# The first expert retrieval in own and halo rounds, its first-table rows ahead and the halo value rows beside the own attention

## The chip, the cores and the metric

The program runs on all 8 cores of one Trainium2 chip. Each core computes 64 of the 512 tokens by itself; nothing is exchanged between cores. The metric is the device time of the slowest core in microseconds (us). Before the change the median of 3 runs was 877.42 us (875.73 to 878.03).

## The reference

Two layers, each a token mixer followed by a PEER retrieval, with a root-mean-square norm ahead of each part and plain residual sums:

```python
# layer 0: x += chunk_gmlp(rmsnorm(x));   layer 1: x += window_sink_attention(rmsnorm(x))
# after each mixer: x += peer_layer(rmsnorm(x))
q  = h @ w_query                                  # 8 heads x 2 halves x 128
s1, s2 = q[:, :, 0] . keys_1, q[:, :, 1] . keys_2 # 128 scores each
v1, i1 = top_k(s1, 16); v2, i2 = top_k(s2, 16)
top_s, idx = top 16 of v1[i] + v2[j]              # of 256 candidates
gate = softmax(top_s)
a = gelu(h . expert_u[idx]) * gate                # first table, rows of 1024 float32
out = sum over heads and k of a * expert_v[idx]   # second table, the value rows
```

The attention looks at the core's own 64 tokens and at the 64 before them (the halo), so a core also needs the result of layer 0 for its halo. Layer 1's retrieval is needed for the own tokens alone.

## The kernel before, in words

Tokens lie on the 128 partitions: own on 0 to 63, halo on 64 to 127. The program is raw engine code: each engine has its own instruction stream, in program order, and semaphores alone tie them together. The stages are the gMLP, the first retrieval, the attention, the second retrieval.

**First retrieval.** There are 8 rounds, one per head, of 16 choices each. A choice `g` is one gather of `u_table` rows (one row of 1024 float32 for each of the 128 partitions, 512 KB) and one gather of `v_table` rows. POOL issues both as indirect DMAs in `gathers` (L413 and L421): the value gather of choice g comes 4 choices behind the first-table gather, so they alternate. VectorE multiplies each first-table row with the normalised tokens and sums it (`retrieve`, L906); the tokens are the PSUM tile `mid`. Between two such dot products DVE does a piece of the routing of the next round (L799 to L859: top 16, candidates, indices). After 4 dots ScalarE takes the gelu (L590), DVE multiplies the gate in (L918), and ScalarE writes a 128x128 diagonal matrix per choice (L600). TensorE adds the value row into PSUM with two matmuls against that diagonal, one per half of the 1024 columns (`add_rows`, L1264). A first-table row stays in one of 8 ring buffers until its dot is done, a value row in one of 6 until it has been added; POOL waits in order for a free buffer.

**Between.** The sums are added to the tokens (L762), then `attention` runs: transposes (L1171), query projection (L1285), keys (L1293), head norms and rotation on DVE (L937 to L947), scores (L1328), values (L1293 again), softmax, output projection (L1353), residual (L985). SP, the queue of the plain loads, starts the attention's constants when all 128 dots are done, and the weights that are still missing (13 MB) when value row 126 has been added (L299, L307).

**Second retrieval.** Own tokens only: two heads share the partitions, own tokens of head A on 0 to 63 and of head B on 64 to 127. So there are 4 rounds of 16 choices, and the diagonal is 128x64; the two halves of the 1024 columns go to the two column halves of the array.

## Time and profile before

| | |
|---|---|
| median of 3 runs | 877.42 us |
| the profiled execution | 879.27 us |
| its span, slowest core (core 5) | 877.5 us |
| PE busy | 609.5 us (69%) |
| DVE busy | 498.1 us (57%) |
| POOL busy | 422.5 us (48%) |
| ACT busy | 218.8 us (25%) |
| moved by DMA | 270.78 MB, mean 309 GB/s |

The page's part 2 cuts the span in 40 slices of 21.9 us. Its last rows show that the DMA engines are busy in nearly every slice and that TensorE's granted clock stands at full in the first retrieval and near half in the second:

```profile
PEclk9999989979999999999999999999895667655556
DMA  9999968999999999999999999999959999999994
GB/s 263 333 339 338 330 224 296 327 266 330 324 321 330 320 323 317 319 325 320 328 320 320 318 315 330 327 325 275 347 185 304 328 318 323 295 317 315 329 311 167
```

In the rows further down, PE is the matmul, PEld its weight load; a float32 matmul leaves two records, so a value row added is four. A row of the chain or the timeline begins with its start and its length in us. In the windows view a stretch has its length, then for each engine busy time and count, the granted clock as a share of full speed, the DMA engines' busy share and GB/s.

### The profile page before, as it was taken

Reading aid. Unit: us, or ns where it says so; the run is one execution under the profiler, and the core shown is the slowest. Engines: PE = TensorE matmul, PEld = TensorE weight load, DVE = VectorE, ACT = ScalarE, POOL = GpSimd, SP = SyncE. Lnnn points to the kernel's source line nnn. Section 1 sums busy time; section 2 is a strip of 40 time slices with the busy share of each in tenths; the row PEclk is TensorE's granted clock in tenths of the full one; section 3 lists DMA queues with packets and bytes.
Section 4 is the critical chain, followed back from the end, with each engine's and each line's share of the span. In section 5 each row is a group of like instructions: output and inputs, shape, how many; then the busy total and the mean of one; then the engine's idle time right before and its main releaser. Section 6 shows DMA issues by size and latency. Waiting matters only on the chain.

```text
span 877.5 us, 7956 instructions; the slowest of 8 cores (867.8 to 877.5 us)
## 1 busy us (share of the span) xinstructions
PE 609.5 (69%) x2732; PEld 274.5 (31%) x2732; DVE 498.1 (57%) x1102; ACT 218.8 (25%) x448; POOL 422.5 (48%) x446
## 2 busy tenths in 40 slices
PE   4899999946667676676765666669973745445666
PEld 2457955623223232232422222225540210101111
DVE  5767899475554645656555564443366556454442
ACT  4656945122012021121201112012331211102100
POOL 7113740076555555565555655642027457545551
PEclk9999989979999999999999999999895667655556
DMA  9999968999999999999999999999959999999994
GB/s 263 333 339 338 330 224 296 327 266 330 324 321 330 320 323 317 319 325 320 328 320 320 318 315 330 327 325 275 347 185 304 328 318 323 295 317 315 329 311 167
DMA packets 62175, 270.78 MB, mean 309 GB/s; under 512 B 7250, under 2 KB 7506, under 8 KB 58168
## 3 DMA queue, kind: packets, MB, share of 16 engines
q0 software_dynamic: 55952, 203.02, 71.8%
q1 hardware_dynamic: 6184, 67.26, 22.9%
q8 instruction: 22, 0.36, 0.2%
q14 instruction: 17, 0.14, 0.1%
HBM read 269.73 MB, written 0.26 MB: 308 GB/s over the span
## 4 chain that ended last, share of the span: by engine, by line
DMA 59%; PE 24%; POOL 5%; DVE 5%; issue 4%; ACT 2%; SPq 0%; POOLq 0%; DVEq 0%; ACTq 0%
DMA arena<-in_v_table,arena 51%; PE acc L1264 8%; DMA arena<-in_u_table,arena 5%; PE acc L1134 4%; DMA raw<-in_stream 3%; POOL arena L421 3%; POOL arena L413 3%; PE mid L1069 2%; DVE wsp L663 1%; PE bank L1190 1%; PE bank L1083 1%; PE bank L1101 1%; ACT wsp L454 1%; PE bank L1353 1%; PE bank L1285 1%
## 5 line engine op out<-in xcount | busy, mean ns | idle before, releaser
L1264 PE MATMUL acc<-arena 128*128 128x512 f32 (+1 forms) x768 | 372.8, 751 | 232.6 <-DMA arena<-in_v_table,arena 196.1
L906 DVE SCALAR_TENSOR_TENSOR arena<-arena,mid 128x1024 f32<-128x1024 f32 x192 | 234.3, 1221 | 273.6 <-DMA arena<-in_u_table,arena 273.4
L421 POOL DMA_INDIRECT arena<-in_v_table,arena x192 | 181.1, 943 | 215.6 <-PE acc L1264 198.1
L1264 PEld LDWEIGHTS acc<-arena 128*128 128x128 f32 (+1 forms) x768 | 111.4, 195 | 479.8 <-issue 419.5
L413 POOL DMA_INDIRECT arena<-in_u_table,arena x192 | 181.9, 947 | 151.5 <-DVE arena L859 100.3
L590 ACT ACTIVATE arena<-arena 128x4 f32<-128x4 f32 x48 | 9.9, 207 | 517.4 <-DVE arena L906 517.4
L663 DVE TENSOR_TENSOR wsp<-raw,wsp 128x2048 bf16<-128x2048 f32 x36 | 85.7, 2412 | 20.2 <-ACT wsp L454 20.2
L454 ACT CAST wsp<-raw 128x2048 bf16<-128x2048 f32 x34 | 63.0, 1903 | 39.3 <-PE bank L1087 15.7
L600 ACT ACTIVATE arena<-ident,arena 128x128 f32<-128x128 f32 x128 | 40.9, 390 | 7.9 <-DVE arena L918 7.9
L1069 PE MATMUL mid<-wsp,arena 128*128 128x512 bf16 x144 | 36.7, 411 | 5.4 <-ACT arena L491 2.2
L1134 PE MATMUL acc<-wsp,arena 128*128 128x512 bf16 x144 | 33.2, 391 | 0.0
L1101 PE MATMUL bank<-arena,wsp 128*128 128x128 bf16 x576 | 33.0, 219 | 0.1
L1101 PEld LDWEIGHTS bank<-arena,wsp 128*128 128x128 bf16 x576 | 32.3, 98 | 1.0 <-issue 0.3
L1190 PEld LDWEIGHTS bank<-arena,raw 128*128 128x128 f32 x256 | 31.2, 201 | 3.4 <-issue 3.4
L1190 PE MATMUL bank<-arena,raw 128*128 128x128 f32 x256 | 31.7, 285 | 0.0
L1069 PEld LDWEIGHTS mid<-wsp,arena 128*128 128x128 bf16 x144 | 13.8, 102 | 26.4 <-issue 3.9
L386 POOL TENSOR_TENSOR arena<-arena,cols 128x384 f32<-128x384 f32 x8 | 13.9, 1738 | 16.5 <-issue 16.5
L1134 PEld LDWEIGHTS acc<-wsp,arena 128*128 128x128 bf16 x144 | 14.1, 100 | 19.0 <-issue 3.4
L918 DVE SCALAR_TENSOR_TENSOR arena<-arena,routing 128x4 f32<-128x4 f32 x48 | 10.8, 224 | 13.2 <-ACT arena L590 13.2
L600 ACT ACTIVATE arena<-twin,arena 128x64 f32<-128x64 f32 x64 | 17.0, 337 | 4.1 <-DVE arena L918 4.1
L1083 PE MATMUL bank<-wsp,arena 128*64 128x256 bf16 x288 | 17.5, 279 | 0.0
L1083 PEld LDWEIGHTS bank<-wsp,arena 128*64 128x64 bf16 x288 | 15.7, 113 | 1.8 <-issue 1.6
(228 smaller groups left out, 512.6 us busy)
## 6 DMA issues: line engine op xcount, KB each, us to landing
raw<-in_stream SPq DMA_DIRECT2D x25, 2048.0 KB, 18.2
wsp<-in_stream SPq DMA_DIRECT2D x4, 2048.0 KB, 14.6
arena<-in_u_table,arena POOLq DMA_INDIRECT x192, 17.1
arena<-in_v_table,arena POOLq DMA_INDIRECT x192, 16.8
raw<-in_stream SPq DMA_DIRECT2D x4, 512.0 KB, 8.9
wsp<-in_stream SPq DMA_DIRECT2D x2, 1024.0 KB, 9.7
xres<-in_x_main SPq DMA_DIRECT2D x1, 512.0 KB, 5.7
arena<-in_mix_main POOLq DMA_DIRECT2D x1, 512.0 KB, 12.8
```

The lines of the kernel that those rows point to most:

```text
L413: pool.indirect_dma_start(u_rows[g % U_RING], None, u_tables[layer], bass.IndirectOffsetOnAxis(ap=expert[:, r, k:k + 1], axis=0)) \
L421: pool.indirect_dma_start(v_rows[g % V_RING], None, v_tables[layer], bass.IndirectOffsetOnAxis(ap=expert[:, r, k:k + 1], axis=0)) \
L454: nc.scalar.copy(parts(c)[0][:, at], raw[c % RAW][:, at]).then_inc(hi_done, 1)
L600: nc.scalar.activation(diag[g % DIAGS][:, 0:m], same[:, 0:m], ACT.Copy, scale=dots[:, r, k:k + 1]).then_inc(sem("diag_ready" + n), 1)
L663: nc.vector.tensor_tensor(parts(c)[1][:, at], raw[c % RAW][:, at], parts(c)[0][:, at], ALU.subtract).then_inc(lo_done, 1)
L906: nc.vector.scalar_tensor_tensor(u_rows[g % U_RING], u_rows[g % U_RING], 1.0, mid[:, :], ALU.mult, ALU.mult, accum_out=dots[:, r, k:k + 1] ...
L1069: mm = nc.tensor.matmul(bank, hT[a_][:, k, :], w[b][:, k, :], start=i == 0 and k == 0, stop=False)
L1083: nc.tensor.matmul(bank_e[OWN * z:OWN * z + OWN, 0:256], heT[a_][:, k, :], w[b][:, k, 256 * z:256 * z + 256], start=first and k == 0 and i ...
L1101: mm = nc.tensor.matmul(bank[:, at], w[b][:, k, at], hT[a_][:, k, :], start=k == 0 and i == 0, stop=k == KT - 1 and i == 2)
L1134: mm = nc.tensor.matmul(accs[half], y_T[c % 2][a_][:, f, :], w[b][:, f, 512 * half:512 * half + 512], start=False, stop=c == NOUT - 1 and ...
L1190: mm = nc.tensor.matmul(bank[:, P * s:P * s + P], w[:, k, at:at + P], x_[:, k, :], start=k == 0, stop=k == KT - 1)
L1264: mm = nc.tensor.matmul(dst, weights, v_rows[g % V_RING][:, 512 * half:512 * half + 512], start=g == 0, stop=g == last)
```

## The change

The first retrieval takes the form of the second. A round is now one pair of heads for the own 64 tokens or one pair for the halo 64, 8 rounds in the order own, halo, halo, halo, halo, own, own, own. It gathers as many rows as before, 128 of each table. The value rows go in another order: the own rounds first, then the halo rounds. While the first 80 first-table rows are gathered, one value row goes out with every five; then one with each; and 4 own and all 64 halo value rows are left for the end, when no first-table row is left. The diagonals are 128x64, and the halo's tokens for the dots are copied to an SBUF tile (`gain_b`), where the own ones stay in PSUM (`mid`). The own half of the attention (transposes, query projection, own keys and values, rotation, the scores against own keys) is put between the halo value rows, on TensorE at fixed row numbers. After the last halo row only the halo's keys and values, its scores and what follows are left. The residual is put into PSUM by a matmul with the identity before the first value row (`begin_acc`).

The value ring grows from 6 to 14 buffers with two weight buffers that are free by then; in the second retrieval the value gather comes 8 choices behind, where it came 4. SP loads the attention's constants early (after 8 dots), the key and value weights whole ahead of the first retrieval, and 12.6 MB (6 chunks of 2 MB) after value row 126. Queries go through a row form and two transposes, as in the second retrieval, and all of them are done in the first 24 choices.

```diff
-U_RING, V_RING, DIAGS = 8, 6, 8
-ARENA = 18504
-ROUNDS = [PH, PH // 2]
+U_RING, V_RING, DIAGS = 8, 6, 16
+V_RINGS = V_RING + 8
+ARENA = 18848
+GROUP = PH // 2
+ROUNDS = [2 * GROUP, GROUP]
 PIECE = TOPK // 2
 WEIGHED = TOPK // 4
 AHEAD = 2
+BEHIND = 8
+OWN_ROWS = GROUP * TOPK
+OWN_TURNS, HALO_TURNS = [0, 5, 6, 7], [1, 2, 3, 4]
+HALO_AT, OWN_AT = 16, 80
...
+        def v_row(layer, v):
+            at = v % V_RINGS
+            if at < V_RING:
+                return v_rows[at]
+            at -= V_RING
+            i = ((D_Q0 + 1, D_Q0 + 2), (D_WO, D_WO + 1))[layer][at // 4]
+            return direct_place(i)[0][:, D * (at % 4):D * (at % 4 + 1)]
+        def v_before(layer, v):
+            return -(-(ROUNDS[0] * TOPK - v % V_RINGS) // V_RINGS) if layer else 0
+        def drawn(layer, v):
+            order = OWN_TURNS + HALO_TURNS if layer == 0 else range(GROUP)
+            return order[v // TOPK], v % TOPK
+        def value_due(v):
+            return WEIGHED + 5 * v if v < TOPK else OWN_AT + WEIGHED + v - TOPK
+        def group_of(r):
+            return int(r in HALO_TURNS)
...
-                sp.wait_ge(sem("dot_done0"), TOPK * PH)
+                sp.wait_ge(sem("dot_done0"), PIECE)
...
+            attention_constants()
+            sp.wait_ge(sem("q_mm"), PH)
+            sp.wait_ge(sem("score_mm"), PH)
+            sp.wait_ge(sem("row_added0"), TOPK * PH - 2)
+            for i in (D_WO, D_WO + 1, D_Q1, D_Q1 + 1, D_Q1 + 3, D_Q1 + 2):
+                dst, loaded, _n = direct_place(i)
+                if i == D_Q1 + 3:
+                    sp.wait_ge(sem("q_proj"), 2)
+                elif i == D_Q1 + 2:
+                    sp.wait_ge(sem("kv_mm"), 4)
+                sp.dma_start(dst[:, :], stream[NSPLIT + i]).then_inc(loaded, 16)
...
-                def gather_v(r, k):
-                    g = r * TOPK + k
-                    if g >= V_RING:
-                        pool.wait_ge(sem("row_added" + n), g - V_RING + 1)
-                    pool.indirect_dma_start(v_rows[g % V_RING], None, v_tables[layer],
+                def gather_v(v):
+                    r, k = drawn(layer, v)
+                    if v >= V_RINGS:
+                        pool.wait_ge(sem("row_added" + n), v - V_RINGS + 1)
+                    elif layer == 0 and v in (V_RING, V_RING + 4):
+                        pool.wait_ge(sem("q_mm"), PH)
+                    pool.indirect_dma_start(v_row(layer, v), None, v_tables[layer],
                                             bass.IndirectOffsetOnAxis(ap=expert[:, r, k:k + 1], axis=0)) \
-                        .then_inc(sem(f"v_loaded{g % V_RING}"), 16)
-                for at in range(TOPK * rounds + WEIGHED):
-                    if at < TOPK * rounds:
-                        gather_u(at // TOPK, at % TOPK)
-                    if at >= WEIGHED:
-                        gather_v((at - WEIGHED) // TOPK, (at - WEIGHED) % TOPK)
+                        .then_inc(sem(f"v_loaded{v % V_RINGS}"), 16)
+                v = 0
+                for at in range(TOPK * rounds):
+                    if layer == 0 and at == 2 * TOPK:
+                        rotation_tables()
+                    gather_u(at // TOPK, at % TOPK)
+                    while v < OWN_ROWS and (value_due(v) if layer == 0 else v + BEHIND) <= at:
+                        gather_v(v)
+                        v += 1
+                for later in range(v, TOPK * rounds):
+                    gather_v(later)
...
+            def halo_mid():
+                act.wait_ge(sem("mid_ready"), 4)
+                for half in range(2):
+                    nc.scalar.copy(gain_b[:, 512 * half:512 * half + 512], pb[4 + half][:, :]).then_inc(sem("halo_mid"), 1)
...
+                    if layer or not group_of(r):
+                        first = TOPK * (r if layer else OWN_TURNS.index(r)) + k0
+                        for v in range(first, first + WEIGHED):
+                            diagonal(v)
+                    if i + AHEAD < rounds:
+                        query(layer, i + AHEAD)
+                if layer == 0:
+                    for v in range(OWN_ROWS, 2 * OWN_ROWS):
+                        diagonal(v)
+                        own_attention(v)
...
+                    x_ = gain_b[:, :] if layer == 0 and group_of(r) else mid[:, :]
                     for k in range(TOPK):
                         g = r * TOPK + k
                         before = (ROUNDS[0] * TOPK // U_RING) * layer
+                        if layer == 0 and g == 0:
+                            dve.wait_ge(sem("mid_ready"), 2)
+                        elif layer == 0 and g == HALO_AT:
+                            dve.wait_ge(sem("halo_mid"), 2)
                         dve.wait_ge(sem(f"u_loaded{g % U_RING}"), 16 * (before + g // U_RING + 1))
-                        nc.vector.scalar_tensor_tensor(u_rows[g % U_RING], u_rows[g % U_RING], 1.0, mid[:, :], ALU.mult, ALU.mult,
+                        nc.vector.scalar_tensor_tensor(u_rows[g % U_RING], u_rows[g % U_RING], 1.0, x_, ALU.mult, ALU.mult,
...
+            def own_attention():
+                dve.wait_ge(sem("row_added0"), OWN_ROWS)
+                dve.wait_ge(sem("q_rows_tr"), PH)
+                nc.vector.tensor_copy(x1c, accs[0]).then_inc(sem("x1_own"), 1)
+                folded_transposed("x1o", 2, 0)
...
+            def attention():
+                dve.wait_ge(sem("peer_out0"), 1)
+                nc.vector.tensor_copy(x1h, accs[1]).then_inc(sem("x1_halo"), 1)
+                folded_transposed("x1h", 2, 1)
...
+            def begin_acc():
+                for g in range(2):
+                    for half in range(2):
+                        rows_, at = slice(OWN * g, OWN * g + OWN), slice(OWN * half, OWN * half + OWN)
+                        nc.tensor.matmul(accs[g][at, :], ident[rows_, rows_], xres[rows_, 512 * half:512 * half + 512],
+                                         start=True, stop=False).then_inc(sem("acc_begun"), 1)
+            def twin_mid(g, banks):
+                rows_ = slice(OWN * g, OWN * g + OWN)
+                for half in range(2):
+                    nc.tensor.matmul(banks[half], twin[rows_, :], xres[rows_, 512 * half:512 * half + 512],
+                                     start=True, stop=True).then_inc(sem("mid_ready"), 1)
...
+                for v in range(last + 1):
+                    later_query(layer, v)
+                    pe.wait_ge(sem("diag_ready" + n), v + 1)
+                    pe.wait_ge(sem(f"v_loaded{v % V_RINGS}"), 16 * (v_before(layer, v) + v // V_RINGS + 1))
+                    acc_ = accs[0 if layer else v // OWN_ROWS]
                     for half in range(2):
-                        at = slice(OWN * half, OWN * half + OWN)
-                        dst, weights = (accs[half], diag[g % DIAGS][:, :]) if layer == 0 else \
-                            (accs[0][at, :], diag[g % DIAGS][:, 0:OWN])
-                        mm = nc.tensor.matmul(dst, weights, v_rows[g % V_RING][:, 512 * half:512 * half + 512],
-                                              start=g == 0, stop=g == last)
-                        if g == last and (half or layer == 0):
-                            mm.then_inc(sem("peer_out" + n), 1)
-                    if g < last:
-                        mm.then_inc(sem("row_added" + n), 1)
-            def attention():
-                transpose_rows("x1_ready", "x1")
-                pe.wait_ge(sem("attn_ss"), 1)
-                nc.tensor.matmul(mids[0][:, 0:1], twin[0:OWN, :], ss[0:OWN, 3:4], start=True, stop=True) \
-                    .then_inc(sem("attn_twin"), 1)
-                x_ = xT.rearrange("p (k t) -> p k t", k=KT)
-                for i in range(2):
-                    wait_direct(D_Q + i)
-                for h, bank in enumerate((pb[7], pb[5])):
+                        mm = nc.tensor.matmul(acc_[OWN * half:OWN * half + OWN, :], diag[v % DIAGS],
+                                              v_row(layer, v)[:, 512 * half:512 * half + 512],
+                                              start=layer == 1 and v == 0, stop=v in (OWN_ROWS - 1, last))
+                    mm.then_inc(sem("row_added" + n if v < last else "peer_out" + n), 1)
+                    if layer == 0:
+                        own_attention(v)
...
+            def own_attention(v):
+                x_, kv = x1T[:, 0, :, :, :], direct(D_KV, 256)
+                if v == 66:
+                    folded_transposed("x1_own", x1c, "x1o")
+                    pe.wait_ge(sem("ss_ready"), 2)
+                    nc.tensor.matmul(pb[5][:, 0:1], twin[:, :], ss[:, 6:7], start=True, stop=True).then_inc(sem("ss_twin"), 1)
+                elif v in (70, 72):
+                    h = (v - 70) // 2
+                    if h == 0:
+                        pe.wait_ge(sem("x1o_T"), 1)
+                        for i in range(2):
+                            wait_direct(D_Q + i)
+                    else:
+                        pe.wait_ge(sem("attn_root"), 1)
                     for k in range(KT):
                         for z in range(2):
+                            mm = nc.tensor.matmul(pb[4 + h][OWN * z:OWN * z + OWN, 0:256], x_[:, k % 4, k // 4, :],
                                                   direct(D_Q + z, 512)[:, k, 256 * h:256 * h + 256],
                                                   start=k == 0, stop=k == KT - 1)
                     mm.then_inc(sem("q_proj"), 1)
+                elif v == 74:
+                    wait_direct(D_KV)
+                    keys_or_values(accs[0][0:OWN, 0:256], x_, kv)
...
+            def attention():
+                x_, kv = x1T[:, 1, :, :, :], direct(D_KV, 256)
+                folded_transposed("x1_halo", x1h, "x1h")
+                pe.wait_ge(sem("ss_ready"), 3)
+                nc.tensor.matmul(pb[5][:, 256:257], twin[:, :], ss[:, 7:8], start=True, stop=True).then_inc(sem("ss_twin"), 1)
+                pe.wait_ge(sem("x1h_T"), 1)
+                for k in range(KT):
+                    for z in range(2):
+                        mm = nc.tensor.matmul(pb[6][OWN * z:OWN * z + OWN, 0:2 * HD], x_[:, k % 4, k // 4, :],
+                                              kv[:, k, 2 * HD * z:2 * HD * z + 2 * HD], start=k == 0, stop=k == KT - 1)
+                mm.then_inc(sem("kv_mm"), 1)
+                keys_or_values(accs[1][OWN:P, 0:256], x_, kv, KT)
```

POOL's gathers at the start of the first retrieval, before; `in_u_table` is the first table, `in_v_table` the value table, and the rows after these alternate on to the end:

```order
L388 TENSOR_TENSOR arena<-arena 128x384
L413 DMA arena<-in_u_table,arena 128x1024 x5
L421 DMA arena<-in_v_table,arena 128x1024
L413 DMA arena<-in_u_table,arena 128x1024
L421 DMA arena<-in_v_table,arena 128x1024
```

Now, some 25 first-table gathers into it, where the rotation tables (L457, 12 small products) stand among them:

```order
L469 DMA arena<-in_u_table,arena 128x1024 x5
L479 DMA arena<-in_v_table,arena 128x1024
L469 DMA arena<-in_u_table,arena 128x1024 x2
L457 TENSOR_TENSOR arena<-arena 128x32 x12
L469 DMA arena<-in_u_table,arena 128x1024 x3
L479 DMA raw<-in_v_table,arena 128x1024
```

Five first-table gathers now stand between two value gathers, where one stood; `raw` are the weight buffers that joined the ring. POOL at the end of the first retrieval now, from the last first-table gather to the second retrieval:

```order
L469 DMA arena<-in_u_table,arena 128x1024
L479 DMA arena<-in_v_table,arena 128x1024 x3
L479 DMA raw<-in_v_table,arena 128x1024 x8
L479 DMA arena<-in_v_table,arena 128x1024 x6
L479 DMA raw<-in_v_table,arena 128x1024 x8
L479 DMA arena<-in_v_table,arena 128x1024 x6
```

The value gathers run on alone there, 69 in a row after the last first-table gather (the first of them is number 59). TensorE at the end of the first retrieval before: the value rows (L1264), then the whole attention up to the scores:

```order
L1264 MATMUL acc<-arena 128x512 x88
L1171 MATMUL bank<-ident,xres 128x128 x8
L1274 MATMUL mid<-small,twin 128x1
L1285 MATMUL bank<-wsp,arena 64x256 x32
L1293 MATMUL bank<-wsp,arena 128x256 x8
L1305 MATMUL mid<-arena,ones 64x512 x4
L1309 MATMUL bank<-bias_row,ones 64x512 x2
L1314 MATMUL bank<-ident,arena 128x128 x4
L1319 MATMUL bank<-ident,arena 128x128 x2
L1328 MATMUL mid<-arena 64x128 x16
```

And now, from value row 64 on (L1402 are value rows; L1432 the query projection, L1411 own keys, own values follow two rows later):

```order
L1299 MATMUL bank<-ident,arena 128x128 x4
L1421 MATMUL bank<-small,twin 128x1
L1402 MATMUL acc<-raw,arena 64x512 x6
L1402 MATMUL acc<-arena 64x512 x2
L1432 MATMUL bank<-wsp,arena 64x256 x16
L1402 MATMUL acc<-arena 64x512 x4
L1432 MATMUL bank<-wsp,arena 64x256 x16
L1402 MATMUL acc<-arena 64x512 x4
L1411 MATMUL acc<-wsp,arena 64x256 x8
```

The two halves of the query projection, the keys and the values stand between pairs of halo value rows instead of behind the last one.

## Rows read from the trace of the kernel before

**Rows 1.** The page's part 4, second line: the chain's shares by line.

```profile
DMA arena<-in_v_table,arena 51%; PE acc L1264 8%; DMA arena<-in_u_table,arena 5%; PE acc L1134 4%; DMA raw<-in_stream 3%; POOL arena L421 3%; POOL arena L413 3%; PE mid L1069 2%; DVE wsp L663 1%; PE bank L1190 1%; PE bank L1083 1%; PE bank L1101 1%; ACT wsp L454 1%; PE bank L1353 1%; PE bank L1285 1%
```

**Rows 2.** Windows of the first retrieval and its tail (columns: section on the profile).

```profile
190.00:590.00 400.00, 269.09 (x672) 108.63 (x672) 215.79 (x552) 67.53 (x187) 229.62 (x243) 0.96 0.99 323
...
592.00:600.00 8.00, 7.36 (x17) 2.98 (x17) 1.12 (x3) 1.49 (x5) 0.00 (x0) 1.00 0.81 231
```

**Rows 3.** Chain, 160 to 176 us: start, length, what.

```profile
163.38 3.82 PE bank L1190 x32
...
167.66 0.73 PE bank L1217 x4
...
175.42 4.70 DMA arena<-in_u_table,arena
```

**Rows 4.** Timeline: end of the squares (ACT); the last value gather (POOL).

```profile
163.64 0.19 ACT L536 ACTIVATION_READ_ACCUMULATOR junk<-xres 128x1 f32 x1
...
590.09 0.94 POOL L421 DMA_INDIRECT arena<-in_v_table,arena  x1 [2.52 <-PE acc L1264]
```

**Rows 5.** DMA issues, 590 to 652 us: count, us to landing.

```profile
arena<-in_v_table,arena POOLq DMA_INDIRECT x1, 9.8
```

**Rows 6.** DVE's groups, 190 to 590 us: busy, mean ns, idle before, releaser.

```profile
L906 DVE SCALAR_TENSOR_TENSOR arena<-arena,mid 128x1024 f32<-128x1024 f32 x123 | 150.2, 1221 | 172.9 <-DMA arena<-in_u_table,arena 172.7
...
L918 DVE SCALAR_TENSOR_TENSOR arena<-arena,routing 128x4 f32<-128x4 f32 x30 | 6.7, 225 | 8.2 <-ACT arena L590 8.2
```

**Rows 7.** Chain from the last value rows to the second retrieval.

```profile
593.04 8.93 PE acc L1264 x20
...
604.30 7.06 PE bank L1285 x64
611.36 3.67 PE bank L1293 x16
...
618.24 0.70 PE bank L1319 x2
...
621.37 5.17 PE acc L1293 x16
...
629.55 7.10 PE bank L1353 x32
636.68 0.70 DVE xres L985
...
638.92 3.70 PE bank L1200 x32
...
643.97 0.73 PE bank L1217 x4
...
651.06 4.69 DMA arena<-in_u_table,arena
```

**Rows 8.** Windows of the weight loads between the retrievals.

```profile
600.00:640.00 40.00, 35.90 (x225) 21.68 (x226) 17.07 (x49) 14.55 (x40) 5.55 (x10) 0.91 0.99 330
```

**Rows 9.** Windows of the second retrieval: middle, a part, its end.

```profile
680.00:850.00 170.00, 96.33 (x246) 20.66 (x244) 85.91 (x211) 24.91 (x75) 94.38 (x100) 0.58 0.99 317
...
800.00:820.00 20.00, 12.26 (x26) 1.95 (x24) 9.64 (x19) 5.50 (x14) 11.65 (x13) 0.50 0.99 317
...
856.00:868.00 12.00, 7.85 (x18) 1.29 (x16) 5.14 (x9) 0.47 (x3) 2.83 (x3) 0.50 0.76 261
868.00:874.00 6.00, 5.47 (x20) 1.46 (x16) 0.47 (x1) 0.80 (x4) 0.00 (x0) 0.82 0.05 22
```

**Rows 10.** Timeline at the end: the last sum and what waited for it.

```profile
867.36 6.13 PE L1264 MATMUL acc<-arena 128*64 128x512 f32 x20 [0.56 <-DMA arena<-in_v_table,arena]
...
873.53 0.69 DVE L1013 TENSOR_TENSOR xres<-xres,acc 128x512 f32<-128x512 f32 x1 [5.83 <-PE acc L1264]
```

**Rows 11.** Timeline at 194 us: a DVE instruction beside a gather's issue.

```profile
193.78 0.94 POOL L421 DMA_INDIRECT arena<-in_v_table,arena  x1 [0.27 <-issue]
...
194.06 0.42 DVE L851 TENSOR_TENSOR junk<-routing,iota 128x256 f32<-128x256 f32 x1
```

More of the change, by code:

```diff
@@ L80, in build @@
         cols = sb("cols", [P, NCOLS])
-        bias_row = sb("bias_row", [1, D])
+        wide = sb("wide", [P, D])
+        bias_row = wide[0:1, :]
         gain_b = sb("gain_b", [P, D])
@@ L280, in _ @@
                     sp.dma_start(spread_row[:, :], b_s).then_inc(sem("bs_loaded"), 16)
-            for i in range(NDIRECT):
+            for i in range(RAW + WSP):
                 dst, loaded, _n = direct_place(i)
@@ new lines, in _ @@
+            own, both = slice(0, OWN), slice(0, P)
+            q_at, k_at = slice(0, SLOTS * HD), slice(SLOTS * HD, QK_HEADS * HD)
+            def own_attention():
[3 more added lines that the diff above has]
+                folded_transposed("x1o", 2, 0)
+                dve.wait_ge(sem("attn_root"), 1)
+                link(nc.vector.reciprocal(rstd[:, 6:7], root[:, 6:7]))
+                dve.wait_ge(sem("attn_loaded"), 16 * 6)
+                for h in range(2):
@@ new lines, in own_attention @@
+                turn(qkv, t_c, t_s, turned, both, q_at, 0)
+                turn(qkv, t_c, t_s, turned, own, k_at, 1)
+                dve.wait_ge(sem("heads_squared"), 1)
+                nc.vector.tensor_reduce(head_ss[:, 0:SLOTS], squares[:, q_at].rearrange("p (h d) -> p h d", d=HD),
+                                        AX_X, ALU.add)
+                nc.vector.tensor_reduce(head_ss[own, SLOTS:QK_HEADS],
+                                        squares[own, k_at].rearrange("p (h d) -> p h d", d=HD), AX_X, ALU.add) \
+                    .then_inc(sem("head_ss"), 1)
@@ new lines, in own_attention @@
+                dve.wait_ge(sem("head_root"), 1)
+                nc.vector.reciprocal(head_rs[:, 0:SLOTS], head_rt[:, 0:SLOTS])
+                link(nc.vector.reciprocal(head_rs[own, SLOTS:QK_HEADS], head_rt[own, SLOTS:QK_HEADS]))
+                for rows_, w, heads in ((both, q_at, slice(0, SLOTS)), (own, k_at, slice(SLOTS, QK_HEADS))):
+                    n = heads.stop - heads.start
+                    t = turned[rows_, w].rearrange("p (h d) -> p h d", d=HD)
+                    last = nc.vector.tensor_tensor(
+                        t, t, head_rs[rows_, heads].unsqueeze(2).broadcast_to([rows_.stop - rows_.start, n, HD]), ALU.mult)
```

596 lines of the change are left out of this document (303 added, 293 removed).

## The prediction

> **What bounds the kernel now.** I read the chain of waits by line first: the landing of rows holds over half of the span, 51% on value rows and 5% on first-table rows [rows 1]. Next the windows. Between 190 and 590 us the DMA engines are 0.99 busy and move 323 GB/s, while DVE has 216 of 400 us to do and PE 269 [rows 2]. In the second retrieval it is 317 GB/s at 0.99 [rows 9]. So both retrievals are bound by bytes, at 524,288 B / 323 GB/s = 1.623 us a row in the first and 1.654 in the second. Then the chain around them. The first gather of the first retrieval is issued at 175.42 and lands after 4.70 us [rows 3]; the last value gather is issued at 590.09 [rows 4] and lands 9.8 us later [rows 5], at 599.9. From there to the first gather of the second retrieval at 651.06 only attention, residual and query are on the chain [rows 7], and the weight loads beside them run at 330 GB/s [rows 8]. The first retrieval's rows alone would end at 175.42 + 4.70 + 255 x 1.623 = 594.0, so 5.9 us are lost; of these 8 x (1 - 231/323) = 2.3 at the tail, where the rate falls to 231 GB/s [rows 2], and 3.6 earlier. The profiled execution took 879.27 us, 1.85 above the median of the runs; I add up against the execution and take the difference off the median.
>
> **The change, part by part.** The bytes of the rows do not change, so the middle of the first retrieval can gain nothing; what can change is its start, its holes and the stretch behind it.
>
> Start. The x0 matmul on the squares stands ahead of query 0; PE now waits for ACT's squares, which end at 163.64 + 0.19 [rows 4], where the query began at 163.38 [rows 3]: with the matmul about +0.6. The query in row form with two transposes took 638.92 to 643.97 = 5.05 us in the second retrieval [rows 7], against 163.38 to 167.66 = 4.28 now [rows 3]: +0.8. First gather at 176.8.
>
> DMA work inside. 1.25 MB of constants move into the stretch: at 323 GB/s 3.9 us, or 0 if they fill holes; I take 3.9, since the engines are 0.99 busy. Half of the key and value weights, 1 MB, come ahead of it; they delay the first rows by 0 to 3.2 us, taken 1.6. The early loss of 3.6 I keep (0 to 3.6). The tail's 2.3 go: 14 value buffers hold the stream open. Last landing so far: 176.8 + 4.7 + 413.9 + 3.9 + 1.6 + 3.6 = 604.5.
>
> DVE in the first 80 choices. Before, one choice came each 3.25 us; now five first-table rows come with one value row, 1.2 x 1.623 = 1.95 us a choice. DVE has 215.79/123 = 1.75 us of work a choice, dots (1.22) and routing together, and waits 8.2/123 = 0.07 for ACT's gelu [rows 2, 6]: 1.82. So DVE is 93% full there and DMA still leads, by 0.13 us a choice. Jitter will cost something; bounds 0 to 10 us (0.13 lost to 0.12 behind, each over 80 choices), taken 1.5, since the 8 buffers cover 8 dots' delay. The halo dots read an SBUF tile instead of PSUM; I leave them at 1.22.
>
> PE in the last 64 rows. A 64-wide row is two matmuls. At full clock a matmul of that width costs 7.10/16 = 0.444 us (L1353) [rows 7], so 0.89 a row; at half clock the second retrieval shows 12.26 us for 6.5 rows, 1.89 [rows 9]. The rows land every 1.623. The own attention put between them is, from the same steps now: query 7.06/2, keys 3.67, values 5.17, scores and transposes near 2 [rows 7], some 14 to 22 us with both transposes and waits. At full clock 64 x 0.89 + 22 = 79 us against 104 of arrivals: hidden. At half clock not. Y is 0 to 8 us; taken 0.5, since PE loses nothing at full clock and the ring covers 14 x 1.623 = 23 us. Last landing 604.5 + 1.5 + 0.5 = 606.5.
>
> On that clock the rows show two things: PE busy 269 of 400 us held 0.96 [rows 2], and 57% busy held 0.50 to 0.58 in the second retrieval, yet five rows on end brought 0.82 [rows 9]. The Trainium skill, "TensorE: Matmul & The Clock Gate", section "HAM oscillation — how this bites in real kernels", says that an engine whose work has waits in it starts each piece cold, which speaks against this change; by it the sum would be that of the second rival.
>
> Behind the last row. Now 51.2 us pass from 599.9 to 651.06. After: last row's sum 1.5 (1.1 to 2.0); copy, transposes, gains 604.30 - 601.97 = 2.3; halo keys, 32 records at 7.06/64 = 3.5; halo values ahead of the key's transpose 3.7 (8 matmuls at 3.67/8), with the rotation beside them; the transposes with their copy 0.8; scores and copies 1.7: 13.5 us, where 599.9 to 621.37 = 21.5 passed. Unchanged: softmax and the sum over values, 621.37 to 629.55, 8.2; output projection 7.10; residual, query and routing 636.68 to 651.06, 14.4 [rows 7]. One more us for a PE that may be at half clock: 44.2 (41 to 47). The weights cannot be late: 12.6 MB at 330 GB/s [rows 8] are 38 us, less than 44, and the output weights come first. First gather of the second retrieval at 606.5 + 44.2 = 650.7, against 651.06: -0.4.
>
> So the stretch behind wins 7.0 and the tail 2.3, and start (1.4), constants (3.9), weights (1.6) and pace (2.0) take 8.9 of them back.
>
> Second retrieval. Its value rows come 8 behind and the ring has 14 places. At the end before, POOL waits for PE and the rate falls to 261 GB/s at 0.76 busy from 856 to 868 [rows 9]; that hole closes. Rows alone are 4.7 + 127 x 1.654 = 214.8; I take 215.3 from first gather to last landing, where it was some 868.5 - 651.06 = 217.4: -2.1. The sum's end at 873.53 [rows 10] was 5.0 behind the landing. With 8 rows landing 1.654 apart at 1.89 a row PE is 7 x 0.24 + 1.9 = 3.5 behind: -1.5. It would be nothing if PE's clock stayed down and rows bunched (0 to -3).
>
> Sum: -0.4 - 2.1 - 1.5 = -4.0 us; 877.42 - 4.0 = **873.4 us**. The bounds added in their likely mix give 867 to 879 for this case alone.
>
> **Rivals.** First, slower: DVE becomes the bound of the first 80 choices. It decides from 2.01 us a choice, where 80 x (2.01 - 1.95) repays the 4.0 won. At 2.1 us it costs 12 us, some 10 more than counted: 883 to 884; at 2.3, 28, about 900. For it: 93% load, and ACT copies all queries in the first 24 choices, so a gelu may stand behind them and DVE behind the gelu; against it: the gelu's wait is 0.27 us in each of 30 now [rows 6], and DVE's busy time is measured.
>
> Second, slower: PE meets the halo rows cold. If half of the phase runs at half clock, 64 x 1.39 + 33 = 122 us against 104: +18, about 891; all of it cold 64 x 1.89 + 44 = 165, 38 beyond arrivals and ring. For it: 0.50 in the second retrieval at the same form; against it: there rows come every 3.3 us, and here every 1.62, so a cold PE is never idle, and back-to-back rows brought 0.82 [rows 9].
>
> Third, much slower: an SBUF operand makes the halo dots wait for POOL's gathers. If each of 64 dots also waited for its 1.2 issues of 0.94 us, a choice costs 1.82 + 1.13 = 2.95, 64 x 1.0 = +64, 937. Against it: a sum of DVE with two SBUF inputs took its usual 0.42 us inside such an issue (193.78 to 194.72) [rows 11]. The Trainium skill, "SBUF — State Buffer", section "Who interferes with whom", states that a DVE instruction with two SBUF inputs contends with a GpSimd instruction that reads SBUF, as a gather reads its row numbers; the row just named does not show it.
>
> Fourth, better: the constants, pace and weights hide and the early loss goes too, 1.5 + 0.5 + 1.6 + 3.6 = 7.2, and 3.2 with the gap at 41: about 863.
>
> Fifth, the change only repays itself: the gap stays near 48 because the halo's chain is as long as the whole attention's, 877.
>
> **How the numbers follow.** The forecast 0.60; DVE 0.15, PE 0.08, the SBUF operand 0.03, the better case 0.10, repaid 0.04. 0.3% is 2.6 us, about what a measurement of this kernel tells from no change; so faster is below 874.8, slower above 880.0. The forecast's own spread puts 0.40 of its 0.60 faster, 0.16 within, 0.04 slower; with the better case faster is 0.50. Same: 0.16 + 0.04, and 0.02 of a mild DVE case: 0.22. Slower: 0.28. The range 862 to 887 leaves out the cold PE, the far DVE case, the third rival, and a little below: about 0.2.
>
> **What would show it.** After: DMA at 0.99 and 323 GB/s from 190 to 500 us, with DVE near 93% busy; if instead DMA falls under 0.95 there and DVE is over 97% busy, the first rival holds. In the last 64 rows PE's granted clock above 0.8 and each value row waiting for its landing; rows that wait for PE mean the second. Halo dots at 1.22 us; 2 us means the third. From last landing to the second retrieval's first gather 44 us, no hole before the last landing, and last landing to last sum 3.5 us. The forecast is wrong if the first gather of the second retrieval comes later than 654, or earlier than 646.

## The result: slower, 884.63 us against 877.42

The changed kernel took 884.63 us (median of 5 runs, 883.29 to 910.31; the 910.31 had one die's cores at a lower clock, 0.66 to 0.67 against 0.71 to 0.73 on the other, and is left out of the ratio); its ratio to the kernel before is 1.0099, 95% interval 1.0063 to 1.0135. Run again in a later set it was 1.0040 (1.0006 to 1.0073). So it is slower, by 0.4% in one set and 1% in the other, where 873.4 us was forecast. The sign that the prediction named for being wrong came too: the first gather of the second retrieval, wanted between 646 and 654 us, starts at 666.50 on the slowest core, and at 655.9 on the mean of the cores.

Part 2 of the page of the profiled execution (core 2, span 882.9 us), 22.1 us a slice:

```profile
PEclk9899979987875555556555669999987755655658
DMA  9999969999969989999999999899886999999995
GB/s 283 332 336 308 317 194 293 320 307 288 320 221 302 308 301 305 285 328 326 323 346 326 330 333 313 262 316 376 268 341 216 333 331 327 329 330 326 318 348 198
```

Slice 12 (243 to 265 us) has 221 GB/s and slices 13 to 17 have 285 to 308, where the kernel before had 317 to 330. The windows, with the columns of [rows 2]; [rows 2] is the first retrieval before:

```profile
230.00:350.00 120.00, 38.85 (x142) 14.09 (x142) 103.55 (x293) 14.17 (x33) 99.50 (x78) 0.57 0.89 292
400.00:500.00 100.00, 53.00 (x116) 8.79 (x116) 46.01 (x108) 15.25 (x47) 54.51 (x59) 0.57 0.99 331
540.00:580.00 40.00, 39.13 (x216) 20.02 (x212) 7.26 (x17) 11.51 (x35) 21.87 (x23) 1.00 0.84 282
...
670.00:870.00 200.00, 108.14 (x276) 22.23 (x274) 109.06 (x272) 30.41 (x96) 118.20 (x125) 0.60 0.99 331
```

Two stretches fall below the 323 GB/s of before: the halo dots (230 to 350) and the own attention's pieces (540 to 580). DVE is only 86% busy in the first, so DVE does not fill it. POOL comes closer: its groups on the same core, 214 to 350 us (busy, mean ns | idle before, releasers), answering to the gathers of [rows 4] at 0.94 us:

```profile
L469 POOL DMA_INDIRECT arena<-in_u_table,arena x60 | 81.1, 1352 | 27.9 <-issue 15.4 <-DVE arena L1003 11.9 <-DVE arena L951 0.6
L479 POOL DMA_INDIRECT raw<-in_v_table,arena x8 | 12.6, 1572 | 2.4 <-issue 2.4
L479 POOL DMA_INDIRECT arena<-in_v_table,arena x4 | 6.5, 1616 | 1.2 <-issue 1.2
L457 POOL TENSOR_TENSOR arena<-arena 128x32 f32<-128x32 f32 x12 | 5.7, 505 | 0.0
```

A gather's issue takes 1.35 to 1.6 us on the mean of a group, and POOL waits for a buffer (L1003) in only 11.9 of 136 us. So POOL looks like the new bound, which the first experiment tests. The timeline shows why its issues are long. L1003 is a halo dot, both inputs in SBUF:

```profile
262.75 0.94 POOL L469 DMA_INDIRECT arena<-in_u_table,arena  x1 [0.30 <-issue]
263.45 1.23 DVE L1003 SCALAR_TENSOR_TENSOR arena<-arena,gain_b 128x1024 f32<-128x1024 f32 x1 [1.40 <-DMA arena<-in_u_table,arena]
263.99 1.50 POOL L469 DMA_INDIRECT arena<-in_u_table,arena  x1 [0.30 <-issue]
...
272.73 1.22 DVE L1003 SCALAR_TENSOR_TENSOR arena<-arena,gain_b 128x1024 f32<-128x1024 f32 x1
272.86 1.91 POOL L469 DMA_INDIRECT arena<-in_u_table,arena  x1 [0.31 <-issue]
```

The gather begun at 272.86, 0.13 us into a dot that ends at 273.95, ends at 274.77, 0.82 us after the dot; that of 263.99 ends 0.81 us after its dot. The one begun at 262.75, ahead of the dot, takes its usual 0.94. So an issue that begins inside such a dot is held until the dot ends, and the dot keeps its 1.22 us. Over the eight cores 465 gathers begin inside a halo dot and take 1.51 us on the mean; 115 have a halo dot begin inside them, and take 0.945 us, the dot 1.22. The Trainium skill, "SBUF — State Buffer", section "Who interferes with whom", says that a DVE instruction with two SBUF inputs contends with a GpSimd instruction that reads SBUF, and that the order of issue decides who blocks; the trace agrees where the gather comes second, but a dot that comes second, as at 263.45, is not lengthened.

By stage, mean of the eight cores of the profiled executions (us; first gather, last value row added, first gather of the second retrieval and last row added, from each core's timeline):

```
                            before  changed  again  forecast of the difference
first gather at              177.5   180.3   179.1   +1.4
to the last value row added  425.7   434.5   436.5   +4.6
to the second retrieval       49.3    41.1    41.8   -6.4
second retrieval, to its end 216.3   213.0   215.0   -3.6
end                          868.8   868.8   872.4   -4.0
```

The prediction cuts its sum at the last landing, +5.2 and -7.0; the table cuts at the last row's sum, which ends 2.07 us after the landing before and was forecast at 1.5, so 0.6 us moves from one row to the other. Cores differ from run to run, so one execution's slowest core says little: in the set with the changed kernel run again, the mean span of the cores over the compared runs was 869.4 us before and 875.3 changed, +5.9.

### The profile page after: what moved, and what is told of

Read it like the earlier page. It is cut to its first block and busy times, and to the rows that moved or that the text cites. A ratio compares the mean times of both kernels' runs of the same rounds, so it can differ in the third digit from the quotient of the medians.

```text
span 882.9 us, 8212 instructions; the slowest of 8 cores (863.9 to 882.9 us)
## 1 busy us (share of the span) xinstructions
PE 550.7 (62%) x2842; PEld 220.9 (25%) x2851; DVE 495.0 (56%) x1105; ACT 220.3 (25%) x463; POOL 457.2 (52%) x448
## 5 line engine op out<-in xcount | busy, mean ns | idle before, releaser
L469 POOL DMA_INDIRECT arena<-in_u_table,arena x192 | 208.6, 1086 | 245.3 <-DVE arena L951 115.3
L1402 PE MATMUL acc<-raw,arena 128*64 128x512 f32 x424 | 163.6, 861 | 157.5 <-DMA raw<-in_v_table,arena 147.6
L1003 DVE SCALAR_TENSOR_TENSOR arena<-arena,mid 128x1024 f32<-128x1024 f32 x128 | 156.2, 1220 | 173.9 <-DMA arena<-in_u_table,arena 173.6
L1402 PE MATMUL acc<-arena 128*64 128x512 f32 x344 | 127.3, 834 | 100.1 <-DMA arena<-in_v_table,arena 97.8
L479 POOL DMA_INDIRECT raw<-in_v_table,arena x106 | 106.0, 1000 | 42.3 <-issue 24.1
L479 POOL DMA_INDIRECT arena<-in_v_table,arena x86 | 84.8, 986 | 41.1 <-issue 21.3
L1402 PEld LDWEIGHTS acc<-raw,arena 128*64 128x64 f32 x424 | 31.8, 173 | 278.2 <-issue 238.2
L1003 DVE SCALAR_TENSOR_TENSOR arena<-arena,gain_b 128x1024 f32<-128x1024 f32 x64 | 77.2, 1220 | 6.2 <-DMA arena<-in_u_table,arena 5.7
L1402 PEld LDWEIGHTS acc<-arena 128*64 128x64 f32 x344 | 26.1, 170 | 195.6 <-issue 156.8
L666 ACT ACTIVATE arena<-twin,arena 128x64 f32<-128x64 f32 x192 | 54.7, 338 | 67.3 <-PE acc L1402 59.0
L1324 PE MATMUL bank<-raw,arena 128*64 128x256 f32 x320 | 44.7, 442 | 1.2 <-ACT gain_b L651 0.8
```

The source lines that it names most:

```text
L469: pool.indirect_dma_start(u_rows[g % U_RING], None, u_tables[layer], bass.IndirectOffsetOnAxis(ap=expert[:, r, k:k + 1], axis=0)) \
L479: pool.indirect_dma_start(v_row(layer, v), None, v_tables[layer], bass.IndirectOffsetOnAxis(ap=expert[:, r, k:k + 1], axis=0)) \
L666: nc.scalar.activation(diag[v % DIAGS], twin[:, 0:OWN], ACT.Copy, scale=dots[:, r, k:k + 1]).then_inc(sem("diag_ready" + n), 1)
L1003: nc.vector.scalar_tensor_tensor(u_rows[g % U_RING], u_rows[g % U_RING], 1.0, x_, ALU.mult, ALU.mult, accum_out=dots[:, r, k:k + 1]).then_ ...
L1324: mm = nc.tensor.matmul(bank[OWN * z:OWN * z + OWN, 0:256], x_, w[:, k, 256 * z:256 * z + 256], start=k == 0, stop=k == KT - 1)
L1402: mm = nc.tensor.matmul(acc_[OWN * half:OWN * half + OWN, :], diag[v % DIAGS], v_row(layer, v)[:, 512 * half:512 * half + 512], start=laye ...
```

## The experiments

**Is it the operand?** The halo dots read PSUM; half of the tokens are then the wrong ones, so the output is not the reference's.

```diff
-                    x_ = gain_b[:, :] if layer == 0 and group_of(r) else mid[:, :]
+                    x_ = mid[:, :]
```

> The 64 halo dots read the PSUM tile mid (the own tokens) instead of the SBUF tile; the halo's dots are so computed with the wrong tokens, and nothing else differs. Theory A, blocked issue: a gather that POOL issues while a dot with two SBUF inputs runs is held until the dot ends, so gathers in the halo rounds took 1.35 to 1.6 us instead of 0.94 and POOL became the bound of the first 80 choices. It expects gathers of 0.94 us everywhere, 320 GB/s or more from 230 to 350 us (259 to 311 on the slowest core of the changed kernel), the time from the first gather to the last value row down by 5 to 8 us on the mean of the cores (434.5), and a median of 874 to 879. Rival B, pace of DVE: DVE's dots and routing fill these choices whatever their operand, so gathers get shorter but DMA stays under 310 GB/s there and the time moves by less than 2 us (883 to 886).

Measured: 876.10 us, 0.9919 (0.9884 to 0.9954) of the kernel before; the changed kernel's is 1.0040 to 1.0099. First gather to last row 427.1. POOL from 230 to 350 us and the windows on its slowest core:

```profile
L469 POOL DMA_INDIRECT arena<-in_u_table,arena x60 | 56.7, 944 | 48.1 <-DVE arena L1003 32.3 <-issue 15.7
...
L457 POOL TENSOR_TENSOR arena<-arena 128x32 f32<-128x32 f32 x12 | 2.6, 248 | 0.0
```
```profile
230.00:260.00 30.00, 16.59 (x90) 7.40 (x88) 26.30 (x70) 5.37 (x12) 19.59 (x31) 0.73 0.99 328
260.00:350.00 90.00, 23.04 (x52) 5.75 (x50) 80.94 (x223) 10.15 (x22) 50.03 (x54) 0.52 0.99 322
```

Gathers are back at 0.944 us, POOL waits for buffers again, and DMA has 0.99 with DVE at 88 to 90%. Theory A holds; DVE's pace (rival B) costs nearly nothing. The rate on the mean of the cores, beside the first execution of the changed kernel, tells where the price lies: from 230 to 260 us it rises from 280 to 324 GB/s, from 260 to 290 from 301 to 323, from 290 to 350 from 315 to 323, an estimate of 4.1, 2.0 and 1.5 us by these numbers. The mean span of the cores is 3.2 us below the kernel before in that set, close to the 4.0 forecast without the held issues; by the slowest core the gain is larger, about 7 us by the ratio.

**Does the operand cost by itself?** In the kernel before, all first-retrieval dots read SBUF:

```diff
-                    src, gain = xres[:, :], acc[:, :]
+                    src, gain, dst = xres[:, :], acc[:, :], gain_b[:, :]
```

> The kernel before, with the normalised tokens of the first retrieval written to an SBUF tile, so that all 128 dots have two SBUF inputs; first-table and value gathers alternate as ever. Theory A: issues that fall into a dot are held to its end here too, so the mean gather of the first retrieval goes from 0.94 to 1.2 us or more. POOL then needs 2 x (1.2 + 0.3) = 3.0 us of the 3.25 that two rows take, so the time should hardly move: 877 to 880. If blocked issues cost DMA time by themselves, whatever the order of the rows, it is 885 or more. If gathers stay at 0.94 us, the operand is not the cause at all.

Measured: 0.9988 (0.9952 to 1.0024); first gather to last row 424.3. POOL from 230 to 350 us:

```profile
L413 POOL DMA_INDIRECT arena<-in_u_table,arena x38 | 42.4, 1115 | 11.6 <-issue 11.0 <-DVE arena L859 0.6
L421 POOL DMA_INDIRECT arena<-in_v_table,arena x38 | 41.0, 1080 | 24.6 <-PE acc L1265 19.1 <-issue 5.5
```

Gathers are longer here too (1.08 to 1.12 us), but POOL still waits 19 us for TensorE: with one dot to two gathers the holding is hidden, as 2 x (1.1 + 0.3) = 2.8 us of POOL fit into the 3.25 us of a choice. In the changed kernel a choice has 1.2 gathers and was to take 1.95 us; at their mean of 1.39 us (100.2 us for the 72 gathers above) they need 1.2 x (1.39 + 0.3) = 2.03, which does not fit.

**What makes the hole at 243 to 265?** The rotation tables (L457), 5.7 us of POOL in the middle of the held gathers, moved from choice 32 to 96, and the changed kernel beside it:

> The changed kernel itself once more, on the chip of this set, so that the mends below have it beside them. Expected 1.000 to 1.012 of the kernel before, gathers of 1.3 us or more in the halo rounds, and the slowest core 6 to 10 us behind the mean of the cores.

> The changed kernel with the 12 small products of the rotation tables, 5.7 us of POOL and their issue, moved from choice 32 to choice 96, behind the halo rounds. Theory A with a break: where held gathers have let the rows in flight run out, a break of POOL costs its full length, and this break is why the loss sits between 230 and 290 us (291 GB/s on the mean of the cores, 315 after it). It expects 305 GB/s or more there and 3 to 6 us less from first gather to last row than the changed kernel. If the held gathers alone make the loss, the stretch stays at 290 to 300 GB/s and the time within 1.5 us.

Measured: 0.9992 (0.9961 to 1.0022) against 1.0040 (1.0006 to 1.0073). First the changed kernel again, then the tables later, each on its slowest core:

```profile
230.00:260.00 30.00, 14.80 (x84) 6.48 (x80) 26.98 (x70) 5.37 (x12) 23.90 (x27) 0.78 0.87 292
260.00:350.00 90.00, 21.32 (x48) 5.70 (x48) 80.01 (x224) 10.15 (x22) 75.84 (x53) 0.50 0.99 315
```
```profile
230.00:260.00 30.00, 16.47 (x92) 7.58 (x90) 26.98 (x75) 5.37 (x12) 21.50 (x19) 0.78 1.00 336
260.00:350.00 90.00, 22.84 (x52) 5.69 (x48) 81.58 (x224) 10.26 (x23) 72.84 (x55) 0.50 0.98 320
```

The hole goes, and first gather to last row falls from 436.5 to 432.8; the rate from 290 to 350 us stays at 312 GB/s (313 in the changed kernel; means of the cores). In the run on PSUM the break stood at the same choice and cost nothing: POOL had time to spare, and the products took 2.6 us, not 5.7. So the break costs because the held gathers leave POOL nothing to spare, and of the price some 4 us are the break's.

**The clump on TensorE.** The own attention's pieces further apart, in the changed kernel and with the halo tokens of rounds 2 to 4 in PSUM banks 4 and 5:

```diff
-                elif v in (70, 72):
+                elif v in (70, 76):
...
```

> The own attention's pieces on TensorE are put further apart: the query halves behind rows 70 and 76, own keys 82, own values 88, the transposes 106, the own scores 118 (70, 72, 74, 76, 92, 110 before), ScalarE's pieces with them. Theory C, clumped pieces: four pieces of 3.4 to 3.7 us within 8 rows put PE behind the arrivals, the ring fills and the DMA share falls to 0.79 to 0.92 between 540 and 580. It expects PE never more than some 4 rows behind, a DMA share of 0.97 or more in the whole halo phase, first gather to last row shorter by 2 to 5 us, and a median of 880 to 883. Rival, hidden clump: the ring's 14 buffers cover it and the late pieces push the end out; within 1 us of the changed kernel or slower.

> Two mends of the changed kernel, whole computation: the halo tokens of halo rounds 2 to 4 are put by TensorE into the two PSUM banks that the queries leave free, so that only the first 16 halo dots read SBUF; and the own attention's pieces stand apart as in the run that spreads them. Theories A and C together expect gathers of 0.94 us in choices 32 to 79, no hole at 540 to 580, first gather to last row 425 to 428 on the mean of the cores, and a median of 869 to 875. If the cores' spread comes from the blocked issues, the slowest core is again within 5 us of the mean; if it comes from the deeper value ring, it stays 8 to 10 us above it and the median is 877 or more.

Measured: 1.0027 (0.9999 to 1.0054) and 0.9994 (0.9952 to 1.0037), with medians of 885.46 and 884.31 us: both missed what was expected of their times. The share between 530 and 560 us rose, on the mean of the cores, from 0.92 to 0.99, but first gather to last row was 437.5 and 434.7: the filled hole did not come back. In both, the own scores had moved to row 118. A third run with the scores left at 110 is below; it gained nothing either. In the second kernel only the first 16 halo dots read SBUF, and the rotation tables still stand among them: 274 GB/s (mean of the cores) are left from 230 to 260 us, while 260 to 350 is back at 318 to 325. The two kernels differ only in where the dots of halo rounds 2 to 4 read their tokens, so these cost 437.5 - 434.7 = 2.8 us. By difference, the rest of the price lies in the first halo round and the break beside it.

**Versions without SBUF operands.** Two own rounds first, so that the queries have left banks 4 and 5 when the halo dots begin; one value row with every three first-table rows:

```diff
-OWN_TURNS, HALO_TURNS = [0, 5, 6, 7], [1, 2, 3, 4]
+OWN_TURNS, HALO_TURNS = [0, 1, 6, 7], [2, 3, 4, 5]
...
-                    x_ = gain_b[:, :] if layer == 0 and group_of(r) else mid[:, :]
+                    x_ = pair[:, :] if layer == 0 and group_of(r) else mid[:, :]
```

> A whole kernel without SBUF operands in the dots: two own rounds come first (own 0 and 1, then the four halo rounds, then own 6 and 7), one value row goes out with every three first-table rows instead of five, and the halo tokens stay in the two PSUM banks that the queries have left by then; diagonals are written a little later so that their ring of 16 does not block. Theory A, blocked issues: gathers of 0.94 us throughout, DMA share 0.98 or more from 230 to 350 us, first gather to last row 424 to 428 on the mean of the cores, 0.985 to 0.993 of the kernel before, and 1.2 to 2.2% faster than the changed kernel in this set. Rival, the order itself (first-table rows ahead and 69 value rows alone at the end) costs the time, whatever the operand: within 0.5% of the changed kernel.

> The kernel of e7_own_first_psum with the own attention's pieces on TensorE behind rows 70, 75, 79, 84 and 102 (70, 72, 74, 76 and 92), the own scores still behind row 110. Theory C, clump: the DMA share of 0.92 to 0.94 between 530 and 560 us becomes 0.99, worth 2 to 3 us, so 0.981 to 0.990 of the kernel before. Rival, hidden: rows in flight cover it and the two are within 1 us of each other.

Measured: 0.9983 (0.9947 to 1.0018), and with the pieces apart 1.0011 (0.9977 to 1.0046). First gather to last row 429.8 and 431.6, where 424 to 428 was expected of the first: neither came as expected. Gathers were at 0.95 us, but one row of the first shows a new stop, on value row 6 (PE L1319 is the query whose weights lie in that place):

```profile
236.75 0.94 POOL L481 DMA_INDIRECT raw<-in_v_table,arena  x1 [8.58 <-PE bank L1319]
```

The other way keeps the changed kernel's order and rewrites `mid` twice; in this kernel and all that follow the rotation tables stand at choice 96:

```diff
...
+                if layer == 0 and v == 1:
+                    pe.wait_ge(sem("dot_done0"), HALO_AT)
+                    twin_mid(1, mids)
+                if layer == 0 and v == TOPK - 2:
+                    pe.wait_ge(sem("dot_done0"), OWN_AT)
+                    twin_mid(0, mids)
...
```

> A whole kernel in the changed kernel's order of rows, with every dot on PSUM: TensorE writes the halo tokens over mid when the 16 own dots are done, and the own tokens again when the 80th dot is done; queries 4 to 7 come behind the first rewriting, and the rotation tables stand at choice 96. DVE waits some 2 us at each rewriting. Theory A, gathers held by dots that read two SBUF tiles, is the whole loss of the changed kernel: gathers 0.94 us, first gather to last row 426 to 430 on the mean of the cores (427 with the wrong tokens in PSUM, 434.5 to 436.5 in the changed kernel), 0.991 to 0.997 of the kernel before. If the operand alone had not been the cause, it stays at 1.000 to 1.008.

> The kernel of e7_own_first_psum with its first value rows later (row v at choice 16 + 2.5 v instead of 8 + 3 v) and the rotation tables at choice 96. There POOL stood 7 to 9 us ahead of value row 6 for the last query, whose weights lie where that row goes, and the rate fell to 300 GB/s between 230 and 260 us. If that stop is the rest of its loss: 320 GB/s or more there, first gather to last row 426 to 428 (429.8), and 0.992 to 0.997 of the kernel before (0.998). If rows in flight covered the stop: as e7_own_first_psum, 0.996 to 1.000.

Measured: 1.0074 (1.0045 to 1.0103), a miss, and 0.9967 (0.9945 to 0.9988). The miss has the same stop, here 9.23 us:

```profile
261.63 0.95 POOL L479 DMA_INDIRECT raw<-in_v_table,arena  x1 [9.23 <-PE bank L1319]
```

It ran at 262 and 291 GB/s from 230 to 260 and 260 to 290 us and at 326 from 290 to 350 (means of the cores). Two more kernels: the rewritten one with its value rows placed around that stop (below), and the one of 0.9967 with its first six value rows earlier:

```diff
-            return WEIGHED + 5 * v if v < TOPK else ...
+            return WEIGHED + 6 * v if v < V_RING else 14 + 9 * v // 2 if v < TOPK else ...
```

> The kernel of e13_mid_rewritten with its value rows 6 to 15 later (choice 14 + 4.5 v, rows 0 to 5 at 4 + 6 v). There POOL stood 9 us ahead of row 6, whose place holds the weights of a query that the rewriting had pushed back, and the rate fell to 262 and 291 GB/s between 230 and 290 us, while 290 to 350, where the halo dots run on PSUM, had 326 instead of 313 to 315. If that stop is what ate the gain, this has 315 GB/s or more from 230 to 290, first gather to last row 427 to 431, and 0.992 to 0.999 of the kernel before. If the order of rows itself costs the time, it stays above 1.003.

> The kernel of e10_own_first_later with its first six value rows earlier (choice 4 + 5 v; rows 6 to 31 at 16 + 2.5 v as there). In that kernel no value row goes out in the first 16 choices, so a choice asks 1.62 us of DMA where DVE needs 1.82, and the rate is 299 to 304 GB/s from 200 to 260 us. If that is DVE's pace, 310 GB/s or more there, 1 to 3 us less from first gather to last row, and 0.993 to 0.996 of the kernel before (0.9967). If not, unchanged.

Measured: 0.9971 (0.9950 to 0.9992) and 0.9954 (0.9934 to 0.9975): both whole kernels beat the kernel before, by 0.3 and 0.5%, the second with 876.53 us against 881.53 on that chip. The first keeps the changed kernel's order of rounds and moves only its first 16 value rows, so the order of rounds was not the cause. Its first gather to last row is 428.7 us, against 432.8 with the tables moved alone; by the ratios (0.9971 and 0.9992) these two are not told apart. Its first-table gathers from 230 to 350 us and a window of it, then two windows of the second, each on its slowest core:

```profile
L469 POOL DMA_INDIRECT arena<-in_u_table,arena x61 | 57.7, 946 | 44.8 <-DVE arena L1000 32.4 <-issue 12.4
...
260.00:350.00 90.00, 28.54 (x70) 8.61 (x70) 78.77 (x213) 12.20 (x26) 54.45 (x58) 0.58 1.00 323
```
```profile
230.00:260.00 30.00, 20.89 (x102) 8.85 (x102) 25.63 (x68) 7.71 (x20) 18.49 (x20) 0.78 1.00 335
260.00:350.00 90.00, 25.32 (x76) 8.13 (x76) 72.65 (x204) 12.15 (x31) 52.86 (x56) 0.58 1.00 326
```

In the second the rate from 230 to 260 us rose as expected (304 to 324 GB/s on the mean of the cores; 305 from 200 to 230), but first gather to last row did not fall (429.6 after 429.4), and its ratio lies within the interval of the kernel it mends.

## Why the prediction was wrong

**The step that failed** is "The halo dots read an SBUF tile instead of PSUM; I leave them at 1.22". They stayed at 1.22; what they hold up is POOL's gathers, and no term of the sum asked whether POOL could issue a gather every 1.62 us. At 0.94 + 0.3 it can; at 1.39 + 0.3, the mean of the held stretch, it can't. The price, by the mean span of the cores, is 5.9 + 3.2 = 9.1 us (the changed kernel against the dots on PSUM, each against the kernel before in its set), or 7.4 to 9.4 by first gather to last row. That is the held gathers and the break of the rotation tables together. The two sides come from two chips, and the run on PSUM computes with wrong tokens; the whole kernel nearest to it, 0.9971, has other value rows too.

**The third rival** had the two engines and the operand right and the sides wrong: it let the dot wait for the gather and came to 937. The row put against it could not decide: in [rows 11] the DVE instruction begins 0.28 us after the gather, and an issue that has begun is not held (262.75 above). What mattered was a gather that begins inside the DVE instruction. The kernel before has no long dot with two SBUF inputs in the first retrieval, but it has short routing instructions with two, and its trace shows the holding there, on the same core:

```profile
373.23 0.42 DVE L857 TENSOR_TENSOR junk<-junk,routing 128x256 f32<-128x256 f32 x1
...
373.42 1.05 POOL L413 DMA_INDIRECT arena<-in_u_table,arena  x1 [0.27 <-issue]
```

This gather ends 0.82 us after the instruction, as behind the halo dots. Read ahead of the run, this row would have spoken for the rival, with the gather as the one that waits.

**DVE in the first 80 choices**: right as far as the run on PSUM shows it. There DVE is 90% busy from 260 to 350 us and DMA has 0.99; the first rival did not come. (Its threshold is off by a little: 80 x (2.01 - 1.95) is 4.8 us and not 4.0.)

**PE in the last rows**: the second rival did not come as told. The granted clock was 0.50 to 0.57 ahead of the halo rows and 1.00 from 540 to 580, and back-to-back rows took 0.91 us each, 27 records or 6.75 rows in 6.17 us:

```profile
558.86 6.17 PE L1402 MATMUL acc<-raw,arena 128*64 128x512 f32 x27
```

But the sum took the own pieces as spread over 104 us, and four of them stand within 8 rows: PE is 39.1 of 40 us busy and the DMA share is 0.84 on that core. What this costs stays open: with the pieces apart the hole is gone and the last row is no earlier, in the changed kernel (437.5 against 436.5) and in the one with two own rounds first (431.6 against 429.8).

**Start**: +1.4 forecast, +2.8 and +1.6 measured. **Constants, weights, early loss and pace**: with the dots on PSUM first gather to last row grows by 1.4 us (427.1 against 425.7) where 4.6 was forecast, so some 3 us of these terms did not come; which of them, no run tells. The fourth rival, which names the constants as hidden, leaves their 3.9 us out of its 7.2.

**Behind the last row**: 41.1 us from the last row's sum, against 49.3 and [rows 7]; 8.2 won where 6.4 was forecast behind that sum. The halo's keys took 1.97 us, not 3.5:

```profile
625.02 1.08 PE L1402 MATMUL acc<-arena 128*64 128x512 f32 x4 [0.19 <-DMA arena<-in_v_table,arena]
...
628.38 1.97 PE L1486 MATMUL bank<-wsp,arena 128*64 128x128 f32 x32 [0.36 <-DVE arena L858]
630.18 3.62 PE L1411 MATMUL acc<-wsp,arena 128*64 128x256 f32 x16
```

**Second retrieval**: -3.3 and -1.3 us where -3.6 was forecast; the hole ahead of its end [rows 9] has closed, with 0.67 busy and 274 GB/s only in its last 6 us:

```profile
866.00:872.00 6.00, 4.54 (x16) 1.42 (x16) 1.45 (x3) 1.27 (x5) 0.00 (x0) 0.72 0.67 274
```

## What to carry to other kernels

When a change moves an operand from PSUM to SBUF, ask which other engine begins an instruction while the long one runs, and sum that engine's issue time against the rate it has to keep, not only the instruction that was changed. A cost that hides with two gathers a dot (0.9988) shows with 1.2 gathers a dot (1.0040 to 1.0099, against 0.9919 with the operand in PSUM). A ring buffer that lies in another stage's weights brings that stage's end into the queue: look at what the first user of the place waits for.

## What the runs showed of the hardware

A gather begun inside a dot with two SBUF inputs ended in most cases 0.80 to 0.83 us after the dot, and took up to 2.0 us instead of 0.94; one that had begun ahead of the dot took 0.945. POOL's small products in the same stretch took 505 ns on the mean, where they took 248 beside dots on PSUM. The dots kept 1.22 us. Near the end of the first retrieval value rows on the slowest core came every 1.28 us, 524,288 B / 1.28 us = 410 GB/s, above the 323 to 331 of the long stretches; why was not tried.

```profile
611.34 1.08 PE L1402 MATMUL acc<-arena 128*64 128x512 f32 x4 [0.20 <-DMA arena<-in_v_table,arena]
612.62 1.08 PE L1402 MATMUL acc<-raw,arena 128*64 128x512 f32 x4 [0.20 <-DMA raw<-in_v_table,arena]
613.90 1.08 PE L1402 MATMUL acc<-raw,arena 128*64 128x512 f32 x4 [0.20 <-DMA raw<-in_v_table,arena]
```
